# Expert tails of 32 rows instead of 64, as four full-precision products beside each other in the columns of TensorE

### Which function is being tuned?

```
def expert_block(args):
    x_blk, e = args
    hcat = x_blk @ w1[e] + b1[e]          # 1024 -> 2048
    glu = jnp.minimum(hcat[:, :D_FF], SWIGLU_LIMIT)
    lin = jnp.clip(hcat[:, D_FF:], -SWIGLU_LIMIT, SWIGLU_LIMIT)
    act = glu * jax.nn.sigmoid(SWIGLU_ALPHA * glu) * (lin + 1.0)
    return (act @ w2[e] + b2[e]).astype(jnp.float32)   # 1024 -> 1024
```

### Which lines change?

A tail has 32 rows, not 64, and the table of rows is laid out for that. A tail takes its products straight from the float32 weights in the slots, as plain fp32 products with a stationary operand of 32 columns: for w1 the four slots' products go to the four groups of 32 output partitions of one bank, for w2 four quarters of the output's columns do. High part and rest of the weights of an expert with tails are now made after the tails' use of the slots, in the full block of the same expert, in halves of a slot each, and the full block takes its products with the rest last. Experts without tails keep the split during the block before; a step `between` makes the split for the first of them. GpSimd no longer copies rows beside each other, and stores the low half of the outputs.

```
-TAIL = P // 2
-BLOCKS = EXPERTS + T * TOP_K // TAIL
-ROWS = (BLOCKS + T // TAIL) * P
+TAIL = P // 4
+TAILS = T * TOP_K // TAIL
+BLOCKS = EXPERTS + TAILS
+ROWS = (EXPERTS * (P - TAIL) + (BLOCKS + T // TAIL) * TAIL + 2 * P) // P * P
...
# TensorE, tail
+            def tail(n, i):
+                pe.wait_ge(x_rest, n * 2 + 2)
+                pe.wait_ge(tail_made, n * 2 + 2)
+                for c in range(W1_SLOTS):
+                    pe.wait_ge(w_loaded[c], i * 32 + 32)
+                pe.sem_inc(passed_pe, 1)
+                for c in range(W1_SLOTS):
+                    bias_row(hc[0][side(group[c]), :], c)
+                ends = {}
+                for q in range(ND):
+                    for c in range(W1_SLOTS):
+                        ends[c] = nc.tensor.matmul(hc[0][side(group[c]), :], x_tail[:, q, :], w[c][:, q, :],
+                                                   start=False, stop=(q == ND - 1))
+                for c in range(W1_SLOTS):
+                    ends[c].then_inc(used[c], 1)
+                turn_x(n + 1)
+                pe.wait_ge(dves, V("act0", n))
+                turn(hc[2], act_t, 0).then_inc(act_turned, 2)
...
+                for q in range(ND):
+                    rows = aT[:, q % Q, side(q // Q)]
+                    for g, (c, cols) in enumerate(quarters):
+                        ends[c] = nc.tensor.matmul(hc[4][side(g), 0:2 * P], rows, w[c][:, q, cols],
+                                                   start=False, stop=(q == ND - 1))
...
# TensorE, one slot's product of a full block
-            def product(c, i, rows_of_bias, q_product):
-                pe.wait_ge(rest_made, i * W1_SLOTS + c + 1)
...
+            def product(c, i):
+                pe.wait_ge(high_made, i * PARTS_OF_W + c * 2 + 1)
+                bias_row(hc[c][:], c)
                 for q in range(ND):
...
+                    if q == Q:
+                        pe.wait_ge(high_made, i * PARTS_OF_W + c * 2 + 2)
+                    nc.tensor.matmul(hc[c][:], x[:, HIGH, q, :], w_high[c][:, q, :], start=False, stop=False)
+                    nc.tensor.matmul(hc[c][:], x[:, REST, q, :], w_high[c][:, q, :], start=False, stop=False)
+                for q in range(ND):
+                    if q % Q == 0:
+                        pe.wait_ge(rest_made, i * PARTS_OF_W + c * 2 + 1 + q // Q)
+                    last = nc.tensor.matmul(hc[c][:], x[:, HIGH, q, :], w_rest[c][:, q, :], start=False, stop=(q == ND - 1))
                 last.then_inc(used[c], 1)
...
# VectorE
             def tail(n, i):
                 line = Line(dve, dves, V, n)
...
+                for c in range(W1_SLOTS):
+                    dve.wait_ge(used[c], n + 1)
+                line("glu0", nc.vector.tensor_scalar(glu[0][0:2 * TAIL, :], hc[0][0:2 * TAIL, :], LIMIT, None, ALU.min))
+                line("lin0", nc.vector.tensor_scalar(lin[0][0:2 * TAIL, :], hc[0][2 * TAIL:P, :], LIMIT, -LIMIT,
+                                                     ALU.min, ALU.max))
+                multiplied(line, 0, n, 2 * TAIL)
+                dve.sem_inc(dves, V.n // 2)
+                dve.wait_ge(act_turned, n * 2 + 1)
+                nc.vector.tensor_copy(aT[:, 0:Q, 0:2 * TAIL], quad(hc[2][:])[:, :, 0:2 * TAIL]).then_inc(act_copied, 2)
                 copy_x(n + 1)
...
             def full(n, i):
                 line = Line(dve, dves, V, n)
...
+                for c in range(W1_SLOTS - 1):
+                    rest(c, i)
+                half(0, line, n)
+                rest(W1_SLOTS - 1, i)
+                half(1, line, n)
+                copy_x(n + 1)
+                low_columns(n)
...
# ScalarE
             def full(n, i):
-                act.sem_inc(low_half_copied, W1_SLOTS)
+                for c in range(W1_SLOTS):
+                    act.wait_ge(used[c], n)
+                    high(c, i)
+                    if c == 2:
+                        sigmoid(0, n, P)
+                copy_act(0, n)
+                sigmoid(1, n, P)
+                copy_x(n + 1)
+                copy_act(1, n)
+                store(n, i)
...
# GpSimd
-            def put_beside(n):
-
-                pool.wait_ge(x_rest, n * 2 + 2)
-                pool.sem_inc(passed, 1)
-                pool.tensor_copy(x_tail[:, :, HIGH, :], x[:, HIGH, :, 0:TAIL])
-                pool.tensor_copy(x_tail[:, :, REST, :], x[:, REST, :, 0:TAIL]).then_inc(beside, 1)
...
+            for n in range(2):
+                pool.dma_start(idx[:], row(row_token, 0, P)).then_inc(low_stored, 16)
+                pool.wait_ge(low_stored, n * 16 + 16)
```

More of the change, by code:

```diff
@@ L1635, in place_rows @@
         V = Steps("m0 m1 m limit expert cnt over extra some none first_one tailed n_tailed n_extra others swap "
-                  "swapped pos gap gapped start start2 full base back rank late whole wholef moved only to place prod "
+                  "swapped pos gap gapped start start2 rows base places full rank turned only to place prod "
                   "dest cast total")
@@ L1677, in _ @@
             line("start2", tt(start, start, swap[:], ALU.add))
-            line("full", tt(full[:], start, extra, ALU.add))
-            line("base", ts(full[:], full[:], float(P), None, ALU.mult))
-            line("back", ts(back[:], extra, -float(P), -float(P), ALU.mult, ALU.add))
+            line("rows", tt(full[:], start, extra, ALU.add))
+            line("base", ts(full[:], full[:], float(TAIL), None, ALU.mult))
+            line("places", ts(swap[:], pos, float(P - TAIL), None, ALU.mult))
+            line("full", tt(full[:], full[:], swap[:], ALU.add))
             dve.wait_ge(pes, 2)
             line("rank", nc.vector.tensor_copy(rank[:], rp[:, 0:NT * EXPERTS].rearrange("p (t e) -> p t e", e=EXPERTS)))
[L1684 to L1687, removed]
+            line("turned", ts(moved[:], rank[:], -2.0, P - 1.0, ALU.mult, ALU.add))
             line("only", nc.vector.scalar_tensor_tensor(out=moved[:], in0=rank[:], scalar=float(P), in1=moved[:],
@@ L1733, in expert_rows @@
     HIGH, REST = 0, 1
+    N4 = P // TAIL
+    PARTS_OF_W = W1_SLOTS * 2
+    group = (0, 2, 1, 3)
     EXPERT, FIRST, TAILS = 0, 1, 2
@@ L1773, in expert_rows @@
         quad = lambda t: t.rearrange("p (n t) -> p n t", t=P)
+        side = lambda g: slice(g * TAIL, g * TAIL + TAIL)
+        start = lambda n, i: i * (P - TAIL) + n * TAIL
+        part_of = lambda t, h: flat(t[:, Q * h:Q * h + Q, :])
         block = ctx.enter_context(nc.Block())
@@ L1778, in entry, with blocks @@
             return eng.value_load(table[0:1, what, bass.ds(i, 1)], min_val=low, max_val=high)
-        def blocks(eng, tail, full):
+        def blocks(eng, tail, full, full_alone, between=None):
             eng.wait_ge(table_made, 1)
@@ L1791, in blocks @@
                 full(first + tails, i)
+            if between:
+                between(tailed)
             with eng.Fori(tailed, EXPERTS) as i:
-                full(entry(eng, FIRST, i, 0, BLOCKS - 1), i)
+                full_alone(entry(eng, FIRST, i, 0, BLOCKS - 1), i)
         @block.sync
@@ L1828, in _, with fetch @@
         def _(pool):
-            def fetch(n):
-                pool.dma_start(idx[:], row(row_token, n * P, P)).then_inc(idx_loaded, 16)
+            def fetch(n, i):
+                pool.dma_start(idx[:], row(row_token, start(n, i), P)).then_inc(idx_loaded, 16)
                 pool.wait_ge(idx_loaded, n * 16 + 16)
@@ L1834, in fetch, with full @@
                                         ).then_inc(gathered, 16)
-            def put_beside(n):
-                pool.wait_ge(x_rest, n * 2 + 2)
-                pool.sem_inc(passed, 1)
-                pool.tensor_copy(x_tail[:, :, HIGH, :], x[:, HIGH, :, 0:TAIL])
-                pool.tensor_copy(x_tail[:, :, REST, :], x[:, REST, :, 0:TAIL]).then_inc(beside, 1)
             def tail(n, i):
                 pool.wait_ge(x_turned, n * 2 + 2)
-                fetch(n + 1)
-                put_beside(n + 1)
-            full = tail
+                fetch(n + 1, i)
+                pool.wait_ge(y_low, n + 1)
+                pool.sem_inc(passed, 1)
+                for h in range(2):
+                    to = row(yb, start(n, i), TAIL)[:, h * HALF:(h + 1) * HALF]
+                    pool.dma_start(to.rearrange("t (g d) -> g t d", g=2), yo[2 * h * TAIL:2 * (h + 1) * TAIL, 0:2 * P]
+                                   ).then_inc(low_stored, 16)
+            def full(n, i):
+                pool.wait_ge(x_turned, n * 2 + 2)
+                fetch(n + 1, i + 1)
+                pool.wait_ge(y_low, n + 1)
+                pool.sem_inc(passed, 1)
+                for h in range(2):
+                    rows = slice(h * P // 2, (h + 1) * P // 2)
+                    pool.dma_start(row(yb, start(n, i), P)[rows, 0:HALF], yo[rows, 0:HALF]).then_inc(low_stored, 16)
             pool.memset(ones[:], 1.0).then_inc(ones_made, 1)
-            pool.memset(once[:, 0:TAIL], 1.0).then_inc(ones_made, 1)
```

(147 more changed lines are left out.)

50 lines of the change are left out of this document (9 added, 41 removed).

### What did one profiled run look like?

One profiled execution on the slowest core, in us unless ns is written; L12 is line 12 of the kernel. 1 busy time (PEld: TensorE's weight loads), 2 busy tenths in 40 slices (PEclk: granted clock), 3 DMA queues, 4 the chain that ended last, 5 costly groups with the idle time before them and its releaser, 6 DMA issues. The chain is left out here.

```text
span 3840.3 us, 62233 instructions
## 1 busy us (share of the span) xinstructions
PE 3293.2 (86%) x22314; PEld 2316.7 (60%) x22315; DVE 1948.3 (51%) x2472; ACT 1342.3 (35%) x1781; POOL 774.2 (20%) x717
## 2 busy tenths in 40 slices
PE   7998343999999589739639999999999999999957
PEld 4886123888888566514426666666666666666646
DVE  4111884444444257542334646464554756657654
ACT  3111322444344256502223434343433444444321
POOL 4000232211121100000041212121221323223230
PEclk9999667999999789869769999999999999999979
DMA  5332233434444100143157566565656899998973
GB/s 167 106 98 73 94 145 132 131 129 163 130 153 138 61 33 23 41 145 109 45 145 244 205 223 226 197 223 200 229 206 245 307 347 341 330 346 327 345 264 121
DMA packets 396469, 690.32 MB, mean 180 GB/s; under 512 B 40140, under 2 KB 144152, under 8 KB 395352
## 3 DMA queue, kind: packets, MB, share of 16 engines
q1 hardware_dynamic: 345912, 530.22, 39.8%
q10 hardware_dynamic: 23008, 85.20, 6.1%
q0 software_dynamic: 27488, 74.11, 5.6%
HBM read 548.49 MB, written 140.98 MB: 180 GB/s over the span
## 5 line engine op out<-in xcount | busy, mean ns | idle before, releaser
L1955 DVE TENSOR_TENSOR wrest<-wslot,whigh 128x4096 fp32r<-128x4096 f32 x132 | 603.9, 4614 | 28.0 <-ACT whigh L1878 28.0
L2059 PE MATMUL hc<-wslot,aTt 128*128 128x512 f32 (+1 forms) x1504 | 562.9, 596 | 0.0
L1878 ACT CAST whigh<-wslot 128x4096 fp32r<-128x4096 f32 x132 | 475.4, 3614 | 135.8 <-DMA bslot<-biases 135.7
L2048 PE MATMUL hc<-whigh,xparts 128*128 128x512 f32 x1024 | 413.2, 404 | 0.0
L2050 PE MATMUL hc<-whigh,xparts 128*128 128x512 f32 x1024 | 403.4, 394 | 0.0
L2049 PE MATMUL hc<-wrest,xparts 128*128 128x512 f32 x1024 | 402.1, 393 | 0.0
L2059 PEld LDWEIGHTS hc<-wslot,aTt 128*128 128x128 f32 (+1 forms) x1504 | 221.1, 173 | 285.3 <-issue 280.2
L1840 POOL CAST xtail<-xparts 128x512 fp32r<-128x512 f32 x48 | 158.0, 3291 | 1148.5 <-DVE xparts L1949 1148.5
L2048 PEld LDWEIGHTS hc<-whigh,xparts 128*128 128x128 f32 x1024 | 192.0, 188 | 67.4 <-issue 29.0
L2050 PEld LDWEIGHTS hc<-whigh,xparts 128*128 128x128 f32 x1024 | 192.4, 188 | 40.9
L2049 PEld LDWEIGHTS hc<-wrest,xparts 128*128 128x128 f32 x1024 | 192.5, 188 | 38.8
(11 more groups left out here) (391 smaller groups left out, 5788.5 us busy)
## 6 DMA issues: line engine op xcount, KB each, us to landing
wslot<-in_w SPq DMA_DIRECT2D x192, 2048.0 KB
expert_out<-zeros ACTq DMA_DIRECT2D x16, 3584.0 KB, 12.1
scan_ops<-res SPq DMA_DIRECT2D x8, 2048.0 KB, 8.1
opt<-scan_ops SPq DMA_DIRECT2D x64, 256.0 KB, 3.2
expert_out<-yo ACTq DMA_DIRECT2D x32, 512.0 KB, 8.4
win<-in_w_in SPq DMA_DIRECT2D x27, 512.0 KB, 4.1
zT<-z POOLq DMA_DIRECT2D x27, 512.0 KB, 3.0
byhead<-scan_ops SPq DMA_DIRECT2D x128, 64.0 KB, 2.9
```

Source lines behind the costliest of these rows:

```text
L1878: nc.scalar.copy(flat(w_high[c]), flat(w[c])).then_inc(high_made, 1)
L1955: nc.vector.tensor_tensor(flat(w_rest[c]), flat(w[c]), flat(w_high[c]), ALU.subtract).then_inc(rest_made, 1)
L2048: nc.tensor.matmul(hc[c][:], x[:, HIGH, q, :], w_high[c][:, q, :], start=False, stop=False)
L2059: return nc.tensor.matmul(out[c], aT[:, q, 0:rows], w[c][:, q, :], start=False, stop=(q == ND - 1))
```

### How fast was the old version?

| | before |
|---|---|
| median time | 3837.08 us |
| profiled execution | 3841.8 us |
| its span | 3840.3 us |
| PE busy | 3293.2 us (86%) |
| DVE busy | 1948.3 us (51%) |
| ACT busy | 1342.3 us (35%) |
| POOL busy | 774.2 us (20%) |
| mean granted TensorE clock | 0.921 |

### Did it help?

New time over old: 1.0036, so close to no change.

The changed kernel takes 3852.72 us in the median (3847.2 to 3858.61, six runs), the kernel before 3838.03 us (3836.8 to 3843.06, six runs). The ratio is 1.0036, with a 95% interval from 1.0024 to 1.0049: slower by 0.36%, where 3750 us was forecast.

A forecast was written before the change was run, and what follows sets the result against it. The prediction took TensorE to bound the kernel from 1984 us on; 8 us gained in each of 15 tails made 120 us, costs left 85 us, so 3750 us, between 3690 and 3820.

The forecast's parts named there:

- Four products side by side: In a tail's w1 and w2 products: four fp32 products in the columns really overlap, some 8 us for w1, 4 to 5 us for w2.
- The chain between them: Between a tail's w1 and w2 products: VectorE steps, transposes and a copy, 5.5 to 6 us, only the next rows' transposes running.
- The load of w2: During a tail: the load starts as the block before ends and allows hardly less than 19 to 20 us a tail.
- The sum of a tail: A new tail, made of w1 products, chain and w2 products, was to take 19 to 20 us.
- The old tail: The kernel before: a pair takes 66.7 us, a block alone about 39 us, so a tail some 27.5 us.
- The small terms: Costs against the gain: about 1 us in each of 15 full blocks, 3 us, 5 us, perhaps one or two 20 us tails.
- the 120 us: Gain from shorter tails before costs: 8 us in each of 15 tails.
- the 85 us: Gain left for the whole kernel after the costs set against 120 us, giving 3750 us.
- The experts without tails: Experts with full blocks only: they stay as they are, held by transfers, which fill 0.95 of their time.

### Why was the prediction wrong?

The prediction was 3750 us (3690 to 3820), a gain of 88 us against 3838 us. Measured were 3852.7 us against 3838.0 us before.

**The main cause.** The new tail takes 25.6 us instead of the 19 to 20 us of the forecast, because two things end too late for it. GpSimd now also stores outputs, and in its order the gather of the next rows stands behind its wait for the outputs of the block before; so the gather starts only when the tail has begun, and the new tail wants the rows 7.1 us after its start, where the old one wanted them after 17.1 us. And the tail begins just as the expert's w2, two slots of 2 MB, starts to load. TensorE waited 8.6 us for the gathered rows in such a tail, with the transfer engines at 0.95 of their time. With the gather started a block earlier the kernel took 3798.5 us, with seven eighths of the w2 loads left out 3796.4 us, with both 3761.2 us. In the last one a tail takes 19.4 us. (The kernels without most of the w2 loads multiply the later experts mostly with the first one's w2; they show only what the loads cost.)

**Four products side by side: right.** The step said that four fp32 products in the columns overlap fully, some 8 us for w1 and 4 to 5 us for w2. Measured were 7.07 us for w1 in every tail but the first of all (10.0 us there), and for w2 3.7 us at full clock and 5.2 to 6.4 us in 8 of 15 tails at a lower one, 4.7 us on average. A product of 128 columns covers 2 x 0.443 us before the change, so 32 of them one after another would be 28.3 us; in 7.07 us they run at four times that. The Trainium skill, in "TensorE: Matmul & The Clock Gate", section "Why this matters for your kernels", gives a measured 2.38 times for three column tiles with 32 columns each. In this trace four such tiles of fp32 give 4.0 times; no run here has three.

**The chain between them: the step that failed.** It said that a chain of 5.5 to 6 us lies between the two products, "in which only the next rows' transposes run". The chain itself is right: 5.3 to 5.4 us from the last w1 product to the first w2 product once nothing else holds it; with the wait for the rows in it, it took 12.3 to 12.9 us. What was missed is that those transposes stand ahead of the tail's own in TensorE's order and need the gather, and when GpSimd comes to start it: in its loop the wait for the outputs, `pool.wait_ge(y_low, n + 1)`, and the stores come before the next `fetch`. The prediction put this wait at nothing and gave no reason. In the kernel before the same lateness costs nothing: with a gather as late as that, it took 3840.9 us (ratio 1.0002).

**The load of w2: too small a term.** The prediction said that it "allows hardly less" than 19 to 20 us. With the gather out of the way, TensorE waited up to 3.7 us for w2, and the tail took 22.0 us: 2.6 us more than with an eighth of the loads. The step had no number for the load itself: in the kernel with the early gather w2 was ready 16.1 us after its first issue, and TensorE asked for it 12.4 us after that issue. Of the 4.73 MB that went through the engines in that time 4.20 MB were weights and 0.52 MB outputs of the block before. The Trainium skill says in "DMA: Bandwidth & Descriptors", section "Issuing engines are not separate DMA queues", that transfers of all issuing engines run on the same 16 transfer engines and interleave. The trace agrees: in the changed kernel 6.6 us passed from the issue of the load of 128 row numbers, on GpSimd's queue, to that of the gather, beside the loads of w2 from another queue, and 3.1 us with an eighth of them.

**The clock.** After the wait of 8.6 us the granted clock was 0.50 (1.2 GHz), and the eight transposes took 1.97 us instead of 1.09 us. In 8 of 15 tails the w2 products still began at the lower level and took 5.2 to 6.4 us instead of 3.7 us; the lengths of the tails, 24.2 to 24.7 us or 26.0 to 27.4 us, differ by about that. The prediction had no term for it. It did not go away with the two waits either: in the kernel with the early gather and an eighth of w2 the w2 products took 5.1 to 6.5 us (granted clock 0.68 in one such stretch), behind the chain's own waits of 2.7 and 0.7 us.

**The sum of a tail: close, in part by luck.** The terms named, 8 us, 4 to 5 us and 5.5 to 6 us, add up to 17.5 to 19 us, where 19 to 20 us were written. With both waits gone a tail took 19.4 us: 7.1 us for w1, 5.4 us of chain, 5.7 us for w2 on average, and 1.2 us between the output copies and the products at both ends. So w1 was set 0.9 us too high, w2 0.7 to 1.7 us too low for the clock, and the last 1.2 us had no term.

**The old tail.** It was taken as 27.5 us, from a full block of about 39 us. The outputs' copies show 40.35 us for a full block alone, so 26.2 us for the old tail. That cost the forecast nothing: the pair of the two was right (66.7 us, measured 66.52 us), and in the changed kernel the full block of a pair takes 39.8 us. With both waits gone a pair takes 59.2 us, a gain of 7.3 us, where 8 us less 1 us was forecast, and the kernel gains 79 us (3761.2 against 3840.1 us), where 88 us was.

**The small terms.** One extra tail was forecast as possible, at 20 us: there was one, at 19.8 us. The terms listed against the 120 us leave 77 us with one such tail and 57 us with two, so the 85 us counted it only in part. The full blocks behind tails were to grow by 1 us; TensorE waited at most 0.2 us in them for VectorE's first rest, so halves of slots with the rest's products last hide the split. The step where the tailed experts end was put at 3 us and cost some 6.3 us: TensorE waited 3.7 us for the first high part there, and ran the next products at a lower clock (0.66 over the first slot, which took 8.7 us instead of 6.0 us). The start was to lose 5 us and gained 8.4 us to the first output; that stretch holds the first tail, and in the kernel before with the late gather it was 4.8 us shorter than in the kernel before itself, so not all of it can be put down to the change.

**The experts without tails: unchanged, but not for the reason given.** The prediction had them "held by transfers". TensorE was busy throughout in them before, at a clock of 1.00, and with seven eighths of the w2 loads left out each still took 40.35 us: TensorE holds them.

### What carries over to other kernels?

When a stage gets shorter, list what used to land under its cover: prefetches, buffers' loads, stores. A gather as late cost nothing in a tail of 26 us; in the one of 19.4 us, the late gather and the load of w2 together cost 6.2 us, most of the 7.3 us to be gained. When an engine takes over a store, look at what comes after its wait in that engine's order; a prefetch belongs ahead of it. And an engine's busy time that falls (here by 142.5 us) is a gain only as far as the waits next to it do not grow.

### What did the runs show of the hardware?

Four fp32 products with 32 columns each, to the four groups of 32 output partitions of one bank, took the time of one: 32 products (64 records) in 7.07 us, which is 8 times the 0.885 us of one product of 128 columns. Their 64 weight loads, 112 ns each on average, cost nothing on top.

A very small transfer pays for its company: behind the load of 128 row numbers (0.5 KB) the gather could start 3.0 to 3.1 us after the load's issue in the tails with the w2 loads cut to an eighth, and 5.7 to 6.6 us after it in those of the changed kernel, beside the full loads.

Short waits already showed in the clock: with a wait of 2.7 us and one of 3.7 us, and a transpose of 0.66 us between them, in the kernel with the early gather, the granted clock was 0.59 in the second wait and 0.63 in the w2 stretch behind it. (Each row has the window, its length, busy us and records of PE, PEld, DVE, ACT, POOL, then the granted clock, the share of the transfer engines, GB/s.)

```profile
2183.20:2186.80 3.60, 0.00 (x0) 0.00 (x0) 2.61 (x6) 3.60 (x3) 0.21 (x1) 0.59 0.64 229
2186.80:2192.00 5.20, 5.14 (x64) 2.55 (x68) 0.00 (x0) 5.20 (x4) 0.77 (x1) 0.63 0.31 101
```

What remains open is why the end of the kernel, behind the last output, is longer (167.3 us before, 171.0 us after, and 171.6 to 174.0 us in the three kernels made from the changed one), and why five of the six runs take 2.6 to 11.4 us more than the profiled one.
